# The second layer's convolution in sixteen 32x32 tiles of TensorE

**Trace summary.** How to read it: one execution, slowest core, us unless ns; L and a number is a source line. 1 busy time by engine, 2 the same in 40 slices (tenths; PEclk the granted TensorE clock), 3 DMA queues, 4 the chain that set the end, 5 groups by cost and what they waited for, 6 DMA issues and landing times.

```text
span 2151.7 us, 36205 instructions; the slowest of 8 cores (2144.5 to 2151.7 us)
## 1 busy us (share of the span) xinstructions
PE 2110.4 (98%) x11480; PEld 1071.4 (50%) x11592; DVE 1419.9 (66%) x1953; ACT 849.5 (39%) x1359; POOL 349.5 (16%) x449
## 2 busy tenths in 40 slices
PE   6999999999999999999999999999999899999998
PEld 3555454545454545444444455555555444444443
DVE  5876665666565656643333487787888569888873
ACT  5641111111111111113333366666676655554541
POOL 2410000000000000000000043333333411111112
PEclk9999999999999999999999999999999999999999
DMA  7816240305242300338884255455444676676643
GB/s 218 200 43 108 48 79 20 58 20 80 40 77 39 59 20 21 82 92 221 235 233 149 30 119 106 101 109 106 89 102 99 141 194 188 173 206 183 179 129 138
DMA packets 155869, 243.90 MB, mean 113 GB/s; under 512 B 12737, under 2 KB 115169, under 8 KB 152866
## 3 DMA queue, kind: packets, MB, share of 16 engines
q1 hardware_dynamic: 136706, 163.41, 27.2%
q0 software_dynamic: 18976, 78.16, 19.4%
HBM read 202.56 MB, written 88.24 MB: 135 GB/s over the span
## 4 chain that ended last, share of the span: by engine, by line
PE 95%; DMA 2%; issue 1%; DVE 1%; ACT 1%; SPq 0%; POOL 0%; DVEq 0%; ACTq 0%; POOLq 0%
PE D L362 41%; PE D L411 21%; PE D L381 11%; PE D L493 10%; PE D L452 8%; PE D L432 3%; DMA XS<-xin 1%; PE D L394 1%; PE D L348 1%; DMA WZ<-wz 1%; DMA CVB<-CVd 0%; DMA Sd<-CA 0%; PE D L485 0%; ACT CVB L650 0%; DVE CVB L904 0%
## 5 line engine op out<-in xcount | busy, mean ns | idle before, releaser
L362 PE MATMUL D<-HN,WA 128*128 128x512 bf16 (+2 forms) x4550 | 896.7, 357 | 4.4 <-ACT HN L568 1.4
L362 PEld LDWEIGHTS D<-HN,WA 128*128 128x128 bf16 x4608 | 450.5, 98 | 439.2 <-issue 5.0
L411 PE MATMUL D<-HN,WAB 128*128 128x460 bf16 (+4 forms) x2304 | 468.6, 358 | 0.0
L411 PEld LDWEIGHTS D<-HN,WAB 128*128 128x128 bf16 x2304 | 220.2, 98 | 202.4
L452 PE MATMUL D<-HN,WZ 128*128 128x512 bf16 x1024 | 231.4, 383 | 8.8 <-DMA WZ<-wz 6.4
L381 PE MATMUL D<-WOA,GT 128*128 128x512 bf16 (+1 forms) x1030 | 230.6, 379 | 1.5 <-issue 0.2
L777 DVE TENSOR_TENSOR PC<-D,XV 128x512 f32<-128x512 f32 (+2 forms) x144 | 91.5, 635 | 202.0 <-PE D L362 201.9
L786 DVE SCALAR_TENSOR_TENSOR AA<-PC,PAR,AA 128x512 f32<-128x512 f32 (+2 forms) x288 | 200.4, 696 | 30.0
L1111 POOL TENSOR_TENSOR ACC<-ACC,CVS 128x1024 f32<-128x1024 f32 x64 | 163.9, 2562 | 293.5 <-DVE CVS L860 292.9
L588 ACT ACTIVATE SZA<-D 128x512 f32<-128x512 f32 (+2 forms) x144 | 79.5, 552 | 329.4 <-PE D L362 329.4
L581 ACT ACTIVATE XV<-D 128x512 f32<-128x512 f32 (+2 forms) x144 | 79.5, 552 | 327.7 <-PE D L362 327.7
(11 more groups left out here) (97 smaller groups left out, 1776.8 us busy)
## 6 DMA issues: line engine op xcount, KB each, us to landing
CVd<-CVS SPq DMA_DIRECT2D x256, 128.0 KB, 2.4
CVB<-CVd SPq DMA_DIRECT2D x128, 256.0 KB, 4.4
XS<-xin SPq DMA_DIRECT2D x32, 512.0 KB, 5.5
XR<-xin SPq DMA_DIRECT2D x32, 512.0 KB, 6.2
H2d<-H SPq DMA_DIRECT2D x32, 512.0 KB, 7.0
OB<-H2d POOLq DMA_DIRECT2D x32, 512.0 KB, 4.3
out<-OB POOLq DMA_DIRECT2D x31, 512.0 KB, 4.5
WA<-wa POOLq DMA_DIRECT2D x15, 1024.0 KB, 14.8
```

The source lines that it names most:

```text
L362: ins = e.matmul(bank, lhsT=WA[j % 4][:, wi, kc, :], rhs=HN[:, kc, TOFF[t]:TOFF[t] + TLEN[t]], start=(kc == 0), stop=(kc == KC - 1))
L411: ins = e.matmul(bank, lhsT=WAB[j % NWAB][:, h, kc, :], rhs=b_view(j, t, HN[:, kc]), start=(kc == 0), stop=(kc == KC - 1))
```

**Old kernel.**

| | us |
|---|---|
| median of 3 runs | 2155.57 (2154.75 to 2278.84) |
| profiled execution, its own time | 2152.77 |
| its span, slowest core | 2151.7 |
| TensorE busy | 2110.4 (98%) |
| VectorE busy | 1419.9 (66%) |
| ScalarE busy | 849.5 (39%) |
| GpSimd busy | 349.5 (16%) |
| L411, projections `ua`, `ub`: 2304 matmuls | 468.6 |
| L432, convolution: 1024 matmuls | 79.0 |
| L452, gate projection: 1024 matmuls | 231.4 |
| L452's one wait for a load of WZ (TensorE idle) | 6.4 |

**Task.**

```python
def causal_dwconv(u, w, b):   # out[t, c] = b[c] + sum_k w[k, c] * u[t - (K-1) + k, c]
...
def mixer_conformer_conv(h, w_in, conv_w, conv_b, ln_g, ln_b, w_out):
    proj = jnp.einsum("btd,de->bte", h, w_in)                 # (B, T, 3*D_INNER)
    ua, ub, z = jnp.split(proj, 3, axis=-1)
    u = ua * jax.nn.sigmoid(ub)                                # GLU
    v = jax.nn.silu(layernorm(causal_dwconv(u, conv_w, conv_b), ln_g, ln_b))   # K = 31
    return jnp.einsum("bte,ed->btd", jax.nn.silu(z) * v, w_out)
...
    for i in range(DEPTH):                                     # DEPTH = 2
        hn = rmsnorm(h, norm_g[i])
        ...                                                    # i = 0: short conv, i = 1: conformer
        h = h + y
    return rmsnorm(h, final_g)[:, N_META:]
```

**Change tried.** The convolution runs in TensorE's 32x32 tiles. For each row group r (the partitions of 4 channels' phases, 32 each) and column group c one matmul is issued with a 32x32 piece of VT itself as weights; UR gives the moving operand, 32 partitions by 128 columns. The sixteen tiles write four PSUM banks, one for each row group, and two steps d accumulate. One call now does 256 of these matmuls, for two quads (64 channels), and stands at two places of a group instead of eight. CW, the mask EB and the builds are gone. VT moves to the place of CW's second half, is loaded at another time, and the late loads of the gate projection's weights no longer wait for the last build. The bias table is reordered, and the store to CVd follows the new order of channels.

```diff
-BUILD_AT = {5: 0, 6: 1, 7: 2, 8: 3}
-SPREAD_LAST = {1: 0, 2: 1, 4: 2, 5: 3, 7: 4}
-SQ_LAST = {2: 1, 4: 2, 6: 3}
 CZ = 10
-
-
-def conv_at(j, t):
-    if t >= 6:
-        return [(j - 1, t - 6)] if j >= 1 else []
-    return [(j - 2, t + 3)] if t < 5 and j >= 2 else []
-
-
-def quads_at(j, t):
-    return [4 * m + g2 // 2 for m, g2 in conv_at(j, t) if g2 % 2 == 1]
+SPREAD_LAST = {1: 0, 3: 1, 4: 2, 5: 3, 7: 4}
+EVAC_LAST = {2: (JC - 2, 2), 3: (JC - 2, 3), CZ: (JC - 1, 0), CZ + 1: (JC - 1, 1), CZ + 3: (JC - 1, 2), CZ + 4: (JC - 1, 3)}
+SQ_LAST = {4: 4 * JC - 6, 6: 4 * JC - 5, CZ + 1: 4 * JC - 4, CZ + 2: 4 * JC - 3, CZ + 4: 4 * JC - 2, CZ + 5: 4 * JC - 1}
+def convs_at(j, t):
+    if t == 6 and j >= 1:
+        return [(j - 1, 0), (j - 1, 1)]
+    return [(j - 2, 2), (j - 2, 3)] if t == 1 and j >= 2 else []
+
+
+def evac_at(j, t):
+    if t in (6, 7) and j >= 1:
+        return [(j - 1, t - 6)]
+    return [(j - 2, t + 1)] if t in (1, 2) and j >= 2 else []
+
+
+def sq_at(j, t):
+    return [4 * m + k for m, k in evac_at(j, t - 1)]
...
-        CW = [at(f"CW{i}", [GP, ND, 128], BF16, 66048 + 16384 * i) for i in range(2)]
         WAB = [at(f"WAB{i}", [2, KC, 128], BF16, 98816 + 4096 * i) for i in range(NWAB)]
-        VT = [at(f"VT{i}", [GP * ND * PH], BF16, 111104 + 4096 * i) for i in range(2)]
+        VT = [at(f"VT{i}", [GP * ND * PH], BF16, 82432 + 4096 * i) for i in range(2)]
         UR = [at(f"UR{i}", [GP, NQ], BF16, 119296 + 8256 * i) for i in range(2)]
...
-            def conv(j, g2):
-                cu = 8 * j + g2
-                if g2 == 0:
+            def conv(j, k):
+                qd = 4 * j + k
+                if k == 0:
                     e.wait_ge(s_ur, NTN * (j + 1))
-                if cu == 0:
+                    e.wait_ge(d_v[j % 2], 16 * (j // 2 + 1))
+                if qd == 0:
                     e.wait_ge(s_hn2, NBLK)
-                if g2 % 2 == 0:
-                    e.wait_ge(s_cw, 4 * j + g2 // 2 + 1)
-                if cu >= 4:
-                    if cu % 2 == 0:
-                        e.wait_ge(s_cva, GU * ((cu - 4) // 2 + 1))
-                    else:
-                        e.wait_ge(s_cvd, (cu - 4) // 2 + 1)
-                bank = banks[cbank[cu % 4]]
-                for gl in range(GU):
-                    g = GU * g2 + gl
+                if k % 2 == 1:
+                    return
+                if qd >= 2:
+                    e.wait_ge(s_cva, GU * qd)
+                    e.wait_ge(s_cvd, qd)
+                for m in range(GU):
                     for d in range(ND):
-                        ins = e.matmul(bank[:, gl * QV:(gl + 1) * QV], lhsT=CW[j % 2][:, g, d, :], rhs=UR[j % 2][:, g, HQ - d:HQ - d + QV],
-                                       start=(d == 0), stop=(d == ND - 1))
-                ins.then_inc(s_cv, 1)
+                        for r in range(CH):
+                            for c in range(CH):
+                                g = 8 * k + 4 * m + (r + c) % 4
+                                col = (r + c) % 4
+                                pt = Dp[CPAIR[r % 2]]
+                                w = VT[j % 2][PH * r:PH * r + PH, PH * (ND * g + d):PH * (ND * g + d + 1)]
+                                ins = e.matmul(pt[PH * col:PH * col + PH, 512 * (r // 2) + QV * m:512 * (r // 2) + QV * (m + 1)],
+                                               lhsT=w, rhs=UR[j % 2][PH * r:PH * r + PH, g, HQ - d:HQ - d + QV],
+                                               start=(d == 0), stop=(d == ND - 1), tile_position=(PH * r, PH * col))
+                ins.then_inc(s_cv, 2)
...
-                    for m, g2 in conv_at(j, t):
-                        conv(m, g2)
+                    for m, k in convs_at(j, t):
+                        conv(m, k)
             for k in range(2 * JC):
                 zproj(k // JC, k % JC)
-                if k < 5:
-                    conv(JC - 2, k + 3)
-                if CZ <= k < CZ + 8:
-                    conv(JC - 1, k - CZ)
+                if k == 1:
+                    conv(JC - 2, 2)
+                    conv(JC - 2, 3)
+                if k in (CZ, CZ + 3):
+                    conv(JC - 1, 2 * ((k - CZ) // 3))
+                    conv(JC - 1, 2 * ((k - CZ) // 3) + 1)
...
-            def conv_evac(j, g2):
-                cu = 8 * j + g2
-                qd = cu // 2
-                e.wait_ge(s_cv, cu + 1)
+            def conv_evac(j, k):
+                qd = 4 * j + k
+                e.wait_ge(s_cv, qd + 1)
                 if qd >= 4:
                     e.wait_ge(d_cvs[qd % 4], 16 * CH * (qd // 4))
                     e.wait_ge(s_sq, qd - 3)
                     e.wait_ge(s_acc1, qd - 3)
-                for gl in range(GU):
-                    g = GU * g2 + gl
-                    e.activation(out=CVS[qd % 4][:, g % (2 * GU), :], in_=banks[cbank[cu % 4]][:, gl * QV:(gl + 1) * QV], func=AF.Identity,
-                                 bias=PARJ[:, j, 6 + g:7 + g], scale=0.5).then_inc(s_cva, 1)
+                for m in range(GU):
+                    e.activation(out=CVS[qd % 4][:, m, :], in_=Dp[CPAIR[qd % 2]][:, m * QV:(m + 1) * QV], func=AF.Identity,
+                                 bias=PARJ[:, j, 6 + 8 * k + m:7 + 8 * k + m], scale=0.5).then_inc(s_cva, 1)
...
-            def build_cw(j, piece):
-                if piece == 0:
-                    e.wait_ge(d_v[j % 2], 16 * (j // 2 + 1))
-                    if j >= 2:
-                        e.wait_ge(s_cv, 8 * (j - 1))
-                n = 2 * GU * ND
-                w = CW[j % 2][:, 2 * GU * piece:2 * GU * (piece + 1)].rearrange("a g d (c p) -> a (g d) c p", c=CH)
-                v = VT[j % 2][:, n * PH * piece:n * PH * (piece + 1)].rearrange("a (n p) -> a n p", p=PH)
-                e.tensor_tensor(out=w, in0=v.unsqueeze(2).to_broadcast([128, n, CH, PH]),
-                                in1=EB[:].rearrange("a (c p) -> a c p", c=CH).unsqueeze(1).to_broadcast([128, n, CH, PH]),
-                                op=ALU.mult).then_inc(s_cw, 1)
-
-            def conv_evac(j, g2):
-                cu = 8 * j + g2
-                qd = cu // 2
-                e.wait_ge(s_cv, cu + 1)
+            def conv_evac(j, k):
+                qd = 4 * j + k
+                e.wait_ge(s_cv, qd + 1)
                 if qd >= 4:
                     e.wait_ge(d_cvs[qd % 4], 16 * CH * (qd // 4))
                     e.wait_ge(s_sq, qd - 3)
                     e.wait_ge(s_acc1, qd - 3)
-                bias = PARJ[:, j, 6 + GU * g2:6 + GU * (g2 + 1)].unsqueeze(2).to_broadcast([128, GU, QV])
-                e.scalar_tensor_tensor(out=CVS[qd % 4][:, GU:2 * GU, :], in0=banks[cbank[cu % 4]].rearrange("a (g q) -> a g q", q=QV), scalar=0.5,
+                bias = PARJ[:, j, 6 + 8 * k + GU:6 + 8 * (k + 1)].unsqueeze(2).to_broadcast([128, GU, QV])
+                e.scalar_tensor_tensor(out=CVS[qd % 4][:, GU:2 * GU, :], in0=Dp[CPAIR[qd % 2]][:, 512:1024].rearrange("a (g q) -> a g q", q=QV), scalar=0.5,
                                        in1=bias, op0=ALU.mult, op1=ALU.add).then_inc(s_cvd, 1)
...
             def load_v(j):
                 if j >= 2:
-                    e.wait_ge(s_cw, 4 * (j - 1))
+                    e.wait_ge(s_cv, 4 * (j - 1))
                 e.dma_start(out=VT[j % 2][:], in_=vp_d[j]).then_inc(d_v[j % 2], 16)
...
-                if b == 26:
-                    load_v(0)
             e.wait_ge(s_hn2, NBLK)
+            load_v(0)
             load_v(1)
             e.memset(ACC[0][:], 0.0).then_inc(s_az, 1)
             e.memset(ACC[1][:], 0.0).then_inc(s_az, 1)
             for j in range(1, JC):
                 if j + 2 < JC:
                     load_wab(j + 2)
-                if j + 1 < JC:
-                    load_v(j + 1)
                 if 2 <= j < 2 + len(WZ_EARLY):
                     load_wz(WZ_EARLY[j - 2], d_wze)
                 if j >= 14:
@@ -1161,15 +1139,16 @@
                     for jz in WZ_LATE[j - 14]:
                         load_wz(jz, d_wzl[j - 14])
                 for t in range(NT):
-                    for qd in quads_at(j, t):
-                        add_cv(qd)
-            e.wait_ge(s_cw, 4 * JC)
+                    for m, k in evac_at(j, t):
+                        add_cv(4 * m + k)
+                    if t == 3 and j >= 2:
+                        load_v(j)
             for jz in WZ_LATE[2]:
                 load_wz(jz, d_wzl[2])
             e.wait_ge(s_pu, 2 * NT * JC)
             for jz in WZ_LATE[3]:
                 load_wz(jz, d_wzl[3])
-            for qd in range(4 * (JC - 2) + 1, 4 * (JC - 1)):
+            for qd in range(4 * (JC - 2) + 2, 4 * (JC - 1)):
                 add_cv(qd)
...
-                for c in range(CH):
-                    e.dma_start(out=CVd[j, :, c, 2 * GU * k:2 * GU * (k + 1), :],
-                                in_=CVS[qd % 4][PH * c:PH * c + PH]).then_inc(d_cvs[qd % 4], 16)
```

(49 more changed lines are left out.)

**Outcome.** The edit hardly moved the run time (-0.28%).

The changed kernel took 2151.93 us (median of 9 runs, 2147.17 at the fastest) against 2155.57 us for the kernel before. The ratio of the two is 0.9972, with a 95% interval of 0.996 to 0.9985; it goes by the executions in which no die ran at a lower clock, whose medians are 2148.50 and 2154.53 us. The forecast was 2165 us, a small loss. The profiled spans of the eight cores went from 2144.5 to 2151.7 us down to 2137.2 to 2147.5 us. (One call of the convolution holds 128 small matmuls, and not 256 as the text on the change has it; there are 32 calls and 4096 such matmuls in the kernel. A call is 256 instructions, since each matmul has a weight load.)

A forecast was written before the change was run, and what follows sets the result against it. TensorE was taken to bound the second layer's convolution stage. Pairs of 70 us plus 6 us of layout changes, replacing 57 us, add about 19; the lost wait returns 9: +10 us, 2165 us, between 2115 and 2212.

The forecast's parts named there:

- TensorE bounds the stage and VectorE's builds buy almost nothing: Second layer's convolution stage: TensorE busy 200.00 of 200.00 us, VectorE 161.75, so dropping 64 builds of 1.22 us gains almost nothing.
- A pair of small load and matmul costs 17 ns: Convolution on TensorE: 4096 pairs, overlapping in part across tiles, at an estimated 17 ns each, 70 us in all.
- full overlap: Lower bound for the convolution: sixteen tiles truly at once with free issue, 256 packs of 56 ns, 14 us.
- the 27 ns of small transposes: Upper bound for the convolution: measured full-array pairs with 32 columns follow after about 27 ns, making 111 us; kernel 2206 us.
- break-even: Pair cost at which the 4096 new pairs equal the old matmuls' 57 us on TensorE: 14 ns.
- 64 layout changes take 6 us: TensorE's 64 changes between the two array layouts around the convolutions add some 6 us.
- The wait of 6.4 us for the gate projection's weights falls away: Stage's tail: the late weight load can be issued earlier, saving TensorE's 6.4 us wait, 9 us with less lowered clock.
- Nobody on the path waits for the stores in 512 B pieces: Convolution stores in 512 B pieces load the queues more, but nothing on the path waits for them; no cost counted.
- The range, 2115 to 2212 us: Whole kernel: predicted bounds around 2165 us; chances 0.14 faster by over 2%, 0.58 within, 0.28 slower.

**Why the prediction missed the sign.**

**The main cause.** On TensorE the convolution itself became cheaper, and most of that gain was lost again to stops, in which TensorE stood still in or behind a group of small matmuls because it had no instructions. 1024 matmuls of 128x128, 0.45 us for eight, became 4096 pairs of 32x32 weight load and matmul, 1.20 us for a call of 128, or 9.4 ns a pair: 57.6 us became 38.4. In the projection stage (115 units of eight before, 29 calls after) that is 51.8 us against 34.8, a gain of 17.0 us. The changes of the array's layout took back about 29 x 0.15 = 4.4 us, the new stops 6.1 us (mean of the cores) and the clock, which fell behind some of the stops, 1.7 us (its mean over the stage was 0.993 to 1.000 by core). That leaves 4.8 us; 4.6 were measured (502.4 to 497.8 us). In the gate stage 13 units became three calls, worth 1.8 us, and one wait was exchanged for one stop; 1.5 us were measured. The sum of 6.1 us is the 0.28%.

**VectorE's relief is a part of it.** In the kernel before, TensorE never stood idle for the weight builds in this stage. But with 62 of them put back into the changed kernel as dead work on VectorE, for which nothing waits, the stops grew from 6.1 to 10.8 us and, in a second pair of runs on one chip, from 7.1 to 9.8 us; the stage took 504.1 and 503.1 us, no less than the 502.4 before the change. In the mean of the eight cores the kernel's span was 2149.6 and 2149.8 us before, 2142.6 and 2142.7 changed, and 2148.3 and 2146.7 with the dead builds. So with that work kept, the rest of the change brings 1.3 and 3.0 us of the 7. By what way VectorE's work lengthens the stops is open.

**That the stops come from the supply of instructions** is shown in two ways. All 50 stops of over 0.5 us in the changed kernel's profile (eight cores, from the first convolution to 80 us into the gate projection) ended 1.20 to 1.57 us behind the end of a 16 KB packet of the instruction queue, and these packets are some 10 us apart. And with half of the pairs left out, 64 in a call in place of 128, and the same number of calls, layout changes, stores and loads, the stops fell from 6.1 to 0.4 us and the projection stage took 473.9 us in the mean and the same on every core to 0.2 us. The kernel's ratio to the kernel before was then 0.983 (with half of the convolution left out). A full call is 256 instructions in 1.2 us. The instruction queue carried 47 packets in the stage's 450 us, 25 before; the 22 more stand against 5584 instructions more, about 254 for a packet. The Trainium skill ("Runtime: NRT & Kernel Launch", Instruction fetch mechanics) says that instructions come in blocks of 16 KiB or 256 instructions, fetched by the engine's own DMA queue, and that issue is slow enough to hide this. The packets here agree in size and in number; that the fetch is hidden held for the kernel before (no idle time in the stage) and not for calls of 256 instructions. Why a packet comes late is not known in every case: in the longest stop of the gate stage a 2 MB load stood ahead of it, but in one of 2.45 us in the projection stage the queues carried next to nothing else.

**Step by step:**

- *TensorE bounds the stage and VectorE's builds buy almost nothing.* The first half was right: before, TensorE was busy for all of the stage. The second failed. With 62 builds put back as dead work, the projection stage was 5.0 us (same chip) and 6.3 us longer, all of it in longer stops of TensorE and the lowered clock behind them; the span in the mean of the cores grew by 4.1 and 5.7 us. In the kernel before, the same builds cost TensorE nothing that a trace shows, as it had no such stops.
- *A pair of small load and matmul costs 17 ns, taken between full overlap (14 us for all 4096 pairs, 3.4 ns each) and the 27 ns of small transposes; the break-even was 14 ns.* This is the step that turned the sign. It cost 9.4 ns, below the break-even: 38.4 us in place of 70. The 27 ns were measured on pairs that use all of the array's columns for their weights; they were no bound for pairs that go to different tiles. With 64 columns in place of 128 the call took 1.14 us and not 1.20, so the cost is hardly that of the array's streaming; whether the weight load or the matmul sets it, no run separates. The Trainium skill ("TensorEngine Tiling (Array Packing)", Instruction Overhead) puts some 60 cycles of overhead on each matmul. At 2.4 GHz, which is the granted clock of 1.00 here, that would be an estimated 25 ns. The measured 9.4 ns from one pair to the next, weight load included, lie far below it where the matmuls rotate over sixteen tiles.
- *64 layout changes take 6 us.* Right in size: about 0.15 us for a change and back, 32 times, is 4.8 us.
- *The wait of 6.4 us for the gate projection's weights falls away, 9 us with the clock.* The wait did fall away on every core, but in the same stretch a stop of 5.0 to 6.9 us inside a call took its place, with the same fall of the clock behind it. It was the worst stop because a 2 MB load of output weights stood ahead of the instruction packet: with that load issued later it fell to 2.3 to 3.1 us. The whole kernel did not gain measurably from that (0.9982, interval 0.9972 to 0.9991, against 0.9972); on one core waits for ScalarE of 2.4 and 1.5 us had come up.
- *Nobody on the path waits for the stores in 512 B pieces.* No wait of TensorE names them. The stores made the packets of the hardware queue 194050 from 136706, at a share of 28.4% from 27.2%.
- *The range, 2115 to 2212 us, held the time; the direction did not.* The pair was mis-sized by some 31 us in one direction, and the stops, of which the forecast had nothing, by 12 us (6.1 in each stage) and the clock behind them in the other. That the total lay only 13 us from the forecast is luck: the errors had opposite signs.

Cutting each call into four of 32 matmuls, with projection matmuls between, did not remove the stops (9.0 us of them) and made the stage 8.6 us longer. So 256 instructions more within some 4 us still brought stops.

**What to carry to other kernels.**

Small matmuls that rotate over sixteen tiles are paid by the pair of weight load and matmul: count pairs times the measured 9.4 ns (for calls of 128 pairs), not columns, and 0.15 us for each change of layout and back. Where a short stretch eats a full packet of instructions, look for idle time put down to "issue" in the middle of a group of equal instructions, and see what the instruction queue and the large loads do at that moment; a 2 MB load in front of such a stretch made one stop some 3 to 4 us longer here, though moving it did not speed up the whole kernel. A saving off the critical path can be worth something where the critical engine has stops of this kind, so test it with dead work and don't only argue it. Where the slowest core's time leaves a small difference open, the mean over the cores can settle it.

**What the runs showed of the hardware that was not expected.**

- 128 pairs of 32x32 weight load and 128-column matmul, rotating over sixteen tiles, took 1.20 us; with 64 columns 1.14 us; 64 pairs with 128 columns showed 0.73 us from the start of the first to the end of the last, against 1.27 us for 128 pairs. From start to start that is 8.1 to 8.2 ns a pair.
- TensorE ran out of instructions for up to 3 us inside or right behind calls of 256 instructions, and for up to 6.9 us with a 2 MB load ahead in the queues; with calls of 128 instructions the idle time was 0.4 us in all. It went on 1.20 to 1.57 us behind the end of a 16 KB packet of the instruction queue.
- 62 VectorE operations of 1.2 us that nothing waits for lengthened TensorE's stops by 2.7 and 4.7 us in the two comparisons, and each of GpSimd's sums from 2.36 to 2.63 us. The mean span of the cores grew by 4.1 and 5.7 us.
